# Other tiles beside the first two attention chunks, masking in front of normalisations, and finer gate maxima

**Trace summary.** How to read it: one execution, slowest core, us unless ns; L and a number is a source line. 1 busy time by engine, 2 the same in 40 slices (tenths; PEclk the granted TensorE clock), 3 DMA queues, 4 the chain that set the end, 5 groups by cost and what they waited for, 6 DMA issues and landing times.

```text
span 959.0 us, 16304 instructions; the slowest of 8 cores (956.4 to 959.0 us)
## 1 busy us (share of the span) xinstructions
PE 926.5 (97%) x5014; PEld 474.3 (49%) x5014; DVE 584.2 (61%) x1071; ACT 450.2 (47%) x831; POOL 206.1 (21%) x226
## 2 busy tenths in 40 slices
PE   3998999999999999999999999999999999999996
PEld 1454555666666654444444444444444444444443
DVE  6849756563433343665478878762867666664756
ACT  2265677677777752345434554651004555553000
POOL 5634645311111122545211111010000000000000
PEclk9999999999999999999999999999999999999999
DMA  9973100432412248574456763696425454540221
GB/s 137 186 133 56 57 1 25 84 75 37 78 35 38 46 116 154 143 164 122 129 112 156 154 141 71 154 201 116 143 78 160 85 87 67 87 68 1 99 99 66
DMA packets 31108, 94.91 MB, mean 99 GB/s; under 512 B 4896, under 2 KB 8352, under 8 KB 30256
## 3 DMA queue, kind: packets, MB, share of 16 engines
q0 software_dynamic: 12832, 52.70, 32.8%
q1 hardware_dynamic: 18192, 41.17, 13.3%
HBM read 125.11 MB, written 16.78 MB: 148 GB/s over the span
## 4 chain that ended last, share of the span: by engine, by line
PE 90%; DVE 3%; issue 2%; DMA 2%; POOL 1%; SPq 0%; ACT 0%; DVEq 0%; ACTq 0%; POOLq 0%
PE ps L860 31%; PE ps L880 16%; PE ps L819 11%; PE ps L840 6%; PE ps L711 5%; PE ps L778 3%; PE ps L825 3%; PE ps L830 3%; PE ps L806 2%; PE ps L807 2%; PE ps L783 2%; PE ps L722 2%; PE ps L733 2%; DMA wqk<-wqk 2%; POOL P L1346 1%
## 5 line engine op out<-in xcount | busy, mean ns | idle before, releaser
L860 PE MATMUL ps<-x1T,wgu 128*128 128x512 bf16 x1408 | 310.2, 379 | 0.8 <-DVE hT L1226 0.8
L860 PEld LDWEIGHTS ps<-x1T,wgu 128*128 128x128 bf16 x1408 | 137.5, 98 | 166.7 <-issue 1.9
L957 ACT ACTIVATE PT<-ps 128x512 bf16<-128x512 f32 (+1 forms) x288 | 154.1, 572 | 84.1 <-PE ps L783 59.0
L819 PE MATMUL ps<-xT,wm 128*128 128x512 bf16 x512 | 126.2, 379 | 0.0
L1002 ACT ACTIVATE abuf<-ps 128x512 f32<-128x512 f32 x88 | 52.6, 598 | 138.2 <-PE ps L860 133.0
L1216 DVE SCALAR_TENSOR_TENSOR cbuf<-abuf,small,cbuf 128x512 f32<-128x512 f32 x88 | 66.0, 750 | 83.4 <-ACT cbuf L1005 83.1
L1395 POOL DMA_DIRECT2D wgu<-wgu x44 | 23.7, 539 | 337.6 <-PE ps L860 337.6
L778 PE MATMUL ps<-q,k 72*128 72x256 bf16 x288 | 79.0, 275 | 2.1 <-DMA q<-bT 1.9
L880 PE MATMUL ps<-wda,hT 128*128 128x512 bf16 (+1 forms) x363 | 80.6, 373 | 0.0
L880 PE MATMUL ps<-wdb,hT 128*128 128x512 bf16 (+1 forms) x363 | 80.6, 373 | 0.0
L1366 POOL TENSOR_TENSOR mix<-m,m 128x512 bf16<-128x512 f32 x32 | 41.6, 1301 | 175.7 <-DVE m L1157 175.7
(11 more groups left out here) (150 smaller groups left out, 1209.0 us busy)
## 6 DMA issues: line engine op xcount, KB each, us to landing
wgu<-wgu POOLq DMA_DIRECT2D x44, 512.0 KB, 5.8
wm<-wm POOLq DMA_DIRECT2D x16, 768.0 KB, 8.5
xres<-x SPq DMA_DIRECT2D x16, 512.0 KB, 6.4
x1s<-row SPq DMA_DIRECT2D x16, 512.0 KB, 3.1
row<-x1s SPq DMA_DIRECT2D x16, 512.0 KB, 4.3
out<-row SPq DMA_DIRECT2D x32, 256.0 KB, 2.0
wda<-wd POOLq DMA_DIRECT2D x5, 512.0 KB, 9.3
wdb<-wd POOLq DMA_DIRECT2D x3, 768.0 KB, 19.9
```

Of the source, the lines that this page charges most:

```text
L819: m = e.matmul(out[:, :], wm[w][:, 8 * q + dt, :], xc[c][:, dt, :], start=dt == 0, stop=dt == 7)
L860: m = e.matmul(out[:, :], wgu[n % 3][:, k, dt, :], x1T[half][:, dt, c * 512:(c + 1) * 512], start=dt == 0, stop=dt == 7)
L957: e.activation(out=PT[i % 6][:, 0:n], in_=ps[i % 2][:, 0:n], func=AF.Exp, scale=0.125).then_inc(exp_done, 1)
```

**Timings so far.**

| | before |
|---|---|
| time, median of 3 runs | 961.7 us (960.51 to 1091.92) |
| the profiled execution's own time | 960.55 us |
| its span on the slowest core (core 1) | 959.0 us |
| spans of all cores | 956.4 to 959.0 us |
| TensorE busy | 926.5 us (97%) |
| VectorE busy | 584.2 us (61%) |
| ScalarE busy | 450.2 us (47%) |
| GpSimd busy | 206.1 us (21%) |
| chain that ended last, by engine | TensorE 90%, VectorE 3%, DMA 2%, issue 2%, GpSimd 1% |

**Computes.**

```python
z = x @ w_in                                   # q, k, v | pool | gates
q, k = apply_rope(q), apply_rope(k)            # 8 heads of 64
gate = where(past, q . mean(k_block), NEG)     # blocks of 256 keys
sel  = top_k(gate, 3)                          # each query: own block (causal) + 3 past blocks
y_attn = softmax(q k^T over those blocks) @ v
y_attn = y_attn @ w_branch_attn
# pooling: trailing mean over 2, 4, 8, 16 positions minus the token, per group of 128 channels
pooled = win_sum / count - u
y_pool = (pooled @ w_pool * pool_scale) @ w_branch_pool
x = layer_norm(ALPHA * x + (sigmoid(ga) * y_attn + sigmoid(gp) * y_pool) @ w_out)
x = layer_norm(ALPHA * x + conv_ffn(x))        # D_FF 2816, depthwise convolution of width 3, gelu
```

**Modification.** It reorders the projection strand and two kinds of VectorE's steps; no operation is added, removed or resized. Four parts:

- Beside the first chunk's attention now stand the value tiles of chunks 1 and 2, a pair of `qk` tiles and one `u` tile; the other `u` tiles of chunks 0 to 2 come beside the second chunk's attention.
- The block choice of chunk 2 and its row transfers (`rows(2)`) stand earlier: ahead of `u_tile(3, 0)` and of the query tiles `rope_pairs(3, (2,))`, behind which they stood.
- The gate maxima are put in four pieces of 8 instructions at four tile ends, not two pieces of 16.
- The mask of a diagonal item is put two items after its scores and in front of the normalisation; before, it was three items after and behind it.

```diff
--- before.py
+++ after.py
@@ -112,9 +112,9 @@
             elif step[0] == "gs":
                 take(step)
                 put(*step)
-                defer(1, "gmax", step[1], 0)
-                defer(2, "gmax", step[1], 2)
-                defer(3, "gsel", step[1])
+                for r in range(4):
+                    defer(1 + r, "gmax", step[1], r)
+                defer(5, "gsel", step[1])
             elif step[0] == "rows":
                 rows(step[1])
             else:
@@ -207,36 +207,40 @@
         o.ring[:] = (2, 5, 6, 7)
         put("ldx", 2)
         past.add(("R", 0))
-        for g in range(4):
-            yield from u_tile(0, g)
-            yield from v_tile(1, g)
+        for r in range(4):
+            yield from v_tile(1, r)
         put("ldx", 3)
         past.add(("R", 1))
+        for r in range(4):
+            yield from v_tile(2, r)
         yield from rope_pairs(2, (0,))
-        yield from u_tile(1, 0)
+        yield from u_tile(0, 0)
         while ("A", 0) not in past:
             yield None
         yield from rope_pairs(2, (1,))
-        yield from u_tile(1, 1)
+        yield from u_tile(0, 1)
+        yield from u_tile(0, 2)
         yield from rope_pairs(2, (2,))
-        yield from u_tile(1, 2)
+        yield from u_tile(0, 3)
+        yield from u_tile(1, 0)
         yield from rope_pairs(2, (3,))
         put("ldrope", 3)
+        yield from u_tile(1, 1)
+        defer(2, "gs", 2)
+        yield from u_tile(1, 2)
+        yield from v_tile(3, 0)
         yield from u_tile(1, 3)
-        defer(2, "gs", 2)
-        yield from v_tile(2, 0)
-        for g in range(3):
-            yield from u_tile(2, g)
-            yield from v_tile(2, g + 1)
+        yield from u_tile(2, 0)
+        yield from v_tile(3, 1)
+        yield from u_tile(2, 1)
+        yield from u_tile(2, 2)
+        yield from rope_pairs(3, (0,))
         yield from u_tile(2, 3)
-        yield from v_tile(3, 0)
-        yield from u_tile(3, 0)
-        yield from rope_pairs(3, (0,))
-        yield from u_tile(3, 1)
-        yield from v_tile(3, 1)
-        yield from rope_pairs(3, (2,))
         rows(2)
         yield 2
+        yield from u_tile(3, 0)
+        yield from rope_pairs(3, (2,))
+        yield from u_tile(3, 1)
         yield from u_tile(3, 2)
         yield from v_tile(3, 2)
         yield from u_tile(3, 3)
@@ -275,16 +279,16 @@
             put("s", i)
             if c == 3 and ITEMS[i - 4][0] == 2 and ITEMS[i - 3][0] == 3:
                 put("ldout", 0)
+            if i >= 2 and ITEMS[i - 2][2] == ITEMS[i - 2][3]:
+                put("tri", i - 2)
             norms()
-            if i >= 3 and ITEMS[i - 3][2] == ITEMS[i - 3][3]:
-                put("tri", i - 3)
             if i >= LAG:
                 pv(i - LAG)
             if i + 1 < len(ITEMS) and ITEMS[i + 1][0] != c:
                 past.add(("A", c))
             yield price[c]
         n = len(ITEMS)
-        for i in range(n - 3, n):
+        for i in range(n - 2, n):
             if ITEMS[i][2] == ITEMS[i][3]:
                 put("tri", i)
         for i in range(n - LAG, n):
@@ -1086,11 +1090,10 @@
                                 in0=ps[bank[("gs", c)]][:, 0:256].rearrange("p (b r n) -> p b r n", b=2, r=2),
                                 in1=bcast(AM[:, 2 * (c - 2):2 * (c - 2) + 2, :], [[64, 2], [0, 2], [1, 64]]), op=ALU.add).then_inc(gate_in, 1)
             elif kind == "gmax":
-                c, r0 = a
+                c, r = a
                 at.wait_ge(gate_in, c - 1)
-                for r in (r0, r0 + 1):
-                    for h in range(H):
-                        e.max(out=srt[:, r, h * 8:(h + 1) * 8], in_=gm[:, r, h * 8:(h + 1) * 8]).then_inc(gate_max, 1)
+                for h in range(H):
+                    e.max(out=srt[:, r, h * 8:(h + 1) * 8], in_=gm[:, r, h * 8:(h + 1) * 8]).then_inc(gate_max, 1)
             elif kind == "gsel":
                 c, = a
                 gv = gm[:].rearrange("p r (h n) -> p (r h) n", n=8)
```

**Forecast.** TensorE was taken to bound the kernel. Gains of 5 us (first chunk), 1.9 us (rows) and 0.8 us (clock), less 1.5 us (second chunk), made 6.2 us, that is 955.5 us, between 952.0 and 960.0.

**Outcome.** The kernel now needs 0.53% more time.

The changed kernel takes 966.4 us (median of 5 runs), the kernel before 961.5 us in the same comparison: the ratio is 1.0053, with a 95% interval of 1.0039 to 1.0067. It is slower by half a per cent, some 5 us. The profiled execution took 965.48 us, with a span of 963.9 us on its slowest core, core 1, which was the slowest before too.

What follows compares the result with a forecast made beforehand.

Steps and rivals of the forecast that it cites:

- the rest of its idle time lies in the first loads, which stay: TensorE's idle time outside the 8.2 us of waits was placed in the kernel's first loads and taken as unchanged.
- 8.2 us of waits: TensorE's idle time beside the first two attention chunks: 4.0 and 2.3 us for masked probabilities, 1.9 us for row transfers.
- what the second chunk gives back: Second chunk's attention: it takes over the pooling tiles with more GpSimd work, diagonal items being rarer; a loss of 1.5 us.
- the way to the other side: Second chunk: VectorE's wait for GpSimd grows, 16 diagonal items cost TensorE 1 us each, about 970 us; slower given 0.03.
- what the first chunk wins: First chunk's attention: fewer waits for pooling tiles' window sums and masks put first win 5 of the 6.3 us.
- the clock: Stretch holding the wait for rows: granted clock 0.93 might stay up without it, 1.7 us, of which half was counted.
- The rows of the third chunk: Row transfers of the third chunk: started earlier, so all of TensorE's 1.9 us wait was counted as won.
- no gain of 2%: Whole kernel: a gain over 2% (19 us) is more than the idle time holds; chance put at 0.01.
- the ceiling of 9.9 us: Most the change could win: 8.2 us of TensorE's waits beside the first two attention chunks and 1.7 us of clock.

**Why the prediction was wrong.**

The prediction was 955.5 us (952.0 to 960.0); measured were 966.4 us against 961.5 us before. Of the 10.9 us between prediction and measurement, 5.1 us are a load that came early, and the other 5.8 us are terms of the sum that did not come true.

**The main cause: a load that the change let go early.** The 1 MB load of the fourth chunk of x is issued by GpSimd, which is in order. Before, it stood behind the window sums of the first chunk's pooling tiles and went out at 77 us; when these tiles were moved to the second chunk's attention, it went out at 50 us, right behind another 1 MB load and among the moves of the second chunk's queries. On the slowest core those then took 13.9 us to land in the median, not 9.9 us, and TensorE stood still for 2.3 to 3.9 us on seven of eight cores. With this load alone put behind a later step, the changed kernel took 961.3 us, level with the kernel before (ratio 1.001), and the moves landed in 8.4 to 10.2 us again; with this load alone put forward, the kernel before took 965.7 us (ratio 1.0058), as slow as the changed one, and the moves landed in 14.0 to 14.8 us. The Trainium skill says in DMA: Bandwidth & Descriptors, section "Issuing engines are not separate DMA queues", that transfers started by different engines run on the same 16 DMA engines and interleave; the 4 us that SyncE's moves lost to GpSimd's load agree with it.

**The step that failed: "the rest of its idle time lies in the first loads, which stay".** That sentence set aside all of TensorE's idle time outside 8.2 us of waits, and with it the prediction put at nothing what the change would do to transfers: the sum took only the waits that the trace before showed. A wait that was not there (at most 0.5 us for the query moves, on any core before) cannot be found in a list of waits. It can be found by asking, of each step that moves, what stood behind it in the order of its engine: behind the pooling tiles' sums stood a load.

**A term mis-sized: what the second chunk gives back.** It was put at 1.5 us. On the slowest core, the second chunk's attention had 2.1 us of waits for VectorE before (a mask of 1.4 us, a block mean of 0.4 us, a mask of 0.3 us). After, it had 7.8 us: masks 3.4 us, rotated tiles that free a bank 2.7 us, pooling products 1.3 us, and 0.5 us for the transpose of the block choice. That is 5.7 us given back. The mechanism was named in the prediction as the way to the other side: VectorE standing in front of the subtraction until GpSimd has the sum. VectorE's wait for the sums grew from 19.2 to 24.2 us. With the sums cut to a fraction of their columns, and the late load, the kernel took 952.2 us instead of 961.3 us, and TensorE's waits for VectorE in the second chunk fell to 1.2 us in all, so these waits hang on the sums. (The kernel before was not run with cut sums; that they came with the move is read from the waits before and after.) But the cost fell less on diagonal items than on what else stands in VectorE's order behind the subtraction, the rotations, whose banks the next tiles need.

**A term mis-sized: what the first chunk wins.** It was put at 5 us. The first chunk's wait for VectorE went from 4.6 us to 1.6 us on the slowest core, so 3.0 us were won. The row of TensorE's wait for masked probabilities named only the last of two things that the same product needs. With the masks alone moved, the wait for masks fell from 6.3 to 0.3 us, and 4.4 us of wait for the normalisation that frees the bank came in its place; that kernel took 959.8 us, no measurable difference (ratio 0.9991, 0.9982 to 1.0001), though about 2 us were won on the cores whose clock held.

**A term that came to nothing: the clock.** Half of 1.7 us, 0.8 us, was counted for a clock that stays up once the wait for the rows is gone. On the slowest core the window from 150 to 175 us is indeed back at 1.00, but that from 50 to 75 us is at 0.93 instead, so nothing was won. The link to that wait was weak from the start: before, all eight cores waited 1.7 to 2.0 us for the rows, and only two of them, the slowest and core 5, had a clock of 0.93 in that window.

**What was right.** The rows of the third chunk: their wait of 1.9 us is gone, on every core. That no gain of 2% was to be had is right too, while the ceiling of 9.9 us was not put to the test by a change that lost time. The finer gate maxima and the earlier rows were not run alone.

The ledger of the slowest core, in TensorE's idle time: first chunk -3.0 us, rows -1.9 us, second chunk +5.7 us, query moves +3.7 us, together +4.5 us; its span grew by 4.9 us. The clock has no part in it, as this core had one window at 0.93 before and one after. Without the load, the change would have been a wash, which is what the changed kernel with the load put late measured (961.3 us).

**What to carry to other kernels.**

When steps are moved away from an engine that also issues loads, look at which loads stood behind them: their place in the order may have been the only thing that spaced them, and it should be set on purpose, by a step that ends when the transfer is wanted. A wait is put down to whatever came last; before a gain is counted, ask what the same instruction needs that came second to last. And a chain through two engines in order (here GpSimd's sum, then VectorE's subtraction) that is moved to another stage takes its waiting with it, and lays it on whatever that stage has queued behind.

**What the runs showed of the hardware.**

A stop of TensorE can be followed by a lower clock, and then costs more than its length; but which stop is followed by one was not the same from core to core. On the slowest core after the change, the 3.7 us wait for transfers went with a granted clock of 0.92 over the 22 us from 53 to 75 us. Between the levels of 2.4 and 1.2 GHz, that is at most 1.8 us of lost work. On core 6, which had the same traffic (a DMA share of 0.79 against 0.81) but not the wait, the clock was 1.00 in that stretch; it fell to 0.93 between 100 and 125 us, where TensorE was idle for 4.6 us, while on the slowest core, also idle for 4.6 us there, it was 1.00. Cores 2 and 5 waited 2.3 and 2.6 us for the transfers and kept 1.00 from 50 to 75 us. In all, three of the eight cores had a window of 25 us at 0.93 before the change; after it all eight had one, and core 0 had two. With the sums cut, TensorE had 2.8 to 3.5 us of waits in both chunks' attention, and the clock was 1.00 in every such window on all cores.

Small moves can take about half as long again beside a second load that another engine issues. The 64 KB moves on SyncE's queue took 8.9 to 10.4 us to land (medians of the eight cores) with one 1 MB load of GpSimd's in flight, and 13.9 to 15.8 us with two.
